# Constant products on TensorE ahead of and inside the banded attention of a fused two-block transformer

**Trace summary.** How to read it: one execution, slowest core, us unless ns; L and a number is a source line. 1 busy time by engine, 2 the same in 40 slices (tenths; PEclk the granted TensorE clock), 3 DMA queues, 4 the chain that set the end, 5 groups by cost and what they waited for, 6 DMA issues and landing times. The chain is left out here.

```text
span 904.3 us, 14432 instructions; the slowest of 8 cores (898.9 to 904.3 us)
## 1 busy us (share of the span) xinstructions
PE 850.5 (94%) x5716; PEld 721.5 (80%) x5716; DVE 562.8 (62%) x1009; ACT 447.9 (50%) x838; POOL 10.7 (1%) x17
## 2 busy tenths in 40 slices
PE   4999999898999989999999999987999999979996
PEld 4866887887989789999999888777999999833332
DVE  5654656648656578998888764377777777450001
ACT  6552324336645446654666644476666665331220
POOL 1000200000000000000000000000000000000000
PEclk9999999959999999999999999988999999967998
DMA  8826502306365225667666552209997777797995
GB/s 266 240 73 121 122 24 87 102 18 220 119 194 176 71 94 187 210 211 210 211 219 205 178 165 95 72 23 298 335 325 230 234 234 234 232 331 236 335 329 173
DMA packets 49826, 168.21 MB, mean 186 GB/s; under 512 B 6320, under 2 KB 9984, under 8 KB 49760
## 3 DMA queue, kind: packets, MB, share of 16 engines
q1 hardware_dynamic: 48704, 163.93, 56.1%
q0 software_dynamic: 1056, 3.36, 2.8%
HBM read 165.43 MB, written 1.84 MB: 185 GB/s over the span
## 5 line engine op out<-in xcount | busy, mean ns | idle before, releaser
L1715 DVE TENSOR_TENSOR w_lo<-raw,w_hi 128x1024 fp32r<-128x1024 f32 x177 | 216.4, 1229 | 25.2 <-ACT w_hi L1267 23.4
L1267 ACT ACTIVATE w_hi<-raw 128x1024 fp32r<-128x1024 f32 x177 | 184.7, 1049 | 58.9 <-PE ps L774 33.3
L713 PE MATMUL ps<-h_x,w_hi 128*128 128x448 f32 (+1 forms) x624 | 197.9, 380 | 5.8 <-DVE h_x L2170 3.8
L715 PE MATMUL ps<-h_x,w_lo 128*128 128x224 f32 (+1 forms) x624 | 165.0, 264 | 0.0
L713 PE MATMUL ps<-a_x,w_hi 128*128 128x448 f32 x448 | 142.8, 378 | 1.2 <-DVE a_x L1748 0.6
L713 PEld LDWEIGHTS ps<-h_x,w_hi 128*128 128x128 f32 x624 | 120.5, 193 | 14.8 <-issue 4.0
L715 PEld LDWEIGHTS ps<-h_x,w_lo 128*128 128x128 f32 x624 | 122.9, 197 | 0.0
L715 PE MATMUL ps<-a_x,w_lo 128*128 128x224 f32 x448 | 117.9, 263 | 0.0
L713 PE MATMUL ps<-mid_x,w_hi 128*128 128x384 f32 x352 | 103.6, 367 | 2.2 <-DVE mid_x L2187 2.2
L713 PEld LDWEIGHTS ps<-a_x,w_hi 128*128 128x128 f32 x448 | 83.9, 187 | 10.0 <-issue 1.9
L715 PE MATMUL ps<-mid_x,w_lo 128*128 128x192 f32 x352 | 89.1, 253 | 0.0
(11 more groups left out here) (319 smaller groups left out, 1324.3 us busy)
## 6 DMA issues: line engine op xcount, KB each, us to landing
raw<-in_weights SPq DMA_DIRECT2D x195, 512.0 KB, 4.6
raw_more<-in_weights SPq DMA_DIRECT2D x55, 512.0 KB, 9.1
raw_last<-in_weights SPq DMA_DIRECT2D x30, 512.0 KB, 13.5
raw_token<-in_weights SPq DMA_DIRECT2D x16, 512.0 KB, 14.2
raw_hidden<-in_weights SPq DMA_DIRECT2D x9, 512.0 KB, 11.9
band_bias<-bias_rows POOLq DMA_DIRECT2D x1, 1536.0 KB, 18.1
h<-in_x_past SPq DMA_DIRECT2D x2, 576.0 KB, 13.3
mem_f<-in_mem_f SPq DMA_DIRECT2D x1, 1024.0 KB, 9.5
```

Source lines behind the costliest of these rows:

```text
L713: mm(ps[:, o % 4, 0:2 * n].rearrange("p (a n) -> p a n", a=2), w_hi[:, t % RING, s], both(k), start=first, stop=False, skip_group_check=True)
L715: return mm(ps[:, o % 4, 0:n], w_lo[:, t % RING, s], x_hi[:, k, c0:c0 + n], start=False, stop=last, skip_group_check=True)
L1267: A_(w_hi[:, t % RING, :], raw_tile(t), ACT.Copy).then_inc(w_hi_ready, 1)
L1715: V.tensor_tensor(w_lo[:, t % RING, :], raw_tile(t), f32(w_hi[:, t % RING, :]), ALU.subtract)\
```

**Starting point.**

| what | value |
|---|---|
| times of 2 runs | 907.72 and 1028.59 us |
| profiled execution | 906.09 us; span of its slowest core 904.3 us |
| span of the 8 cores | 898.9 to 904.3 us, mean granted clock 0.951 to 0.958 |
| TensorE busy in the span | 850.5 us (94%) |
| scores of the band, L1212 | x16, mean 594 ns |
| transposes of the band, L1222 | x16, mean 435 ns |
| values of the band, L1233 | x64, mean 328 ns |
| first and last L1233 start | 806.7 and 817.8 us |
| 802 to 804 us | PE busy 1.91 of 2.00, DVE 1.93, granted clock 0.50, DMA share 0.97 |
| 808 to 810 us | PE busy 2.00 of 2.00, DVE 0.97, granted clock 0.50, DMA share 0.99 |
| 836 to 850 us | PE busy 14.00 of 14.00, granted clock 1.00, DMA share 1.00 |
| 850 to 873 us | PE busy 22.70 of 23.00, granted clock 1.00, DMA share 1.01 |
| 873 to 894 us | PE busy 19.34 of 21.00, granted clock 1.00, DMA share 0.93 |

**Reference program.**

```python
x = first_block(x, ...)      # mixer, cross attention, MLP
# second block, layer 0: conformer convolution, SwiGLU
# second block, layer 1:
kv = rmsnorm(h, norm_kv) @ w_kv
q = (rmsnorm(h, norm_mix[1]) @ w_q).reshape(B, S, 16, 64)
# banded attention: 128-key window, 16 query heads, 4 key heads
s = einsum('bnqhgd,bnkhd->bnhgqk', qb, k_band) * 64 ** -0.5
s = where(mask, s + bias, -1e30)
m = maximum(max(s), sink)
p = exp(s - m); probs = p / (sum(p) + exp(sink - m))
h = h + einsum('bnhgqk,bnkhd->bnqhgd', probs, v_band) @ w_o
h = h + swiglu_ffn(rmsnorm(h, norm_ffn[1]), w_up, w_down)
return rmsnorm(h, norm_final)
```

**Change tried.** Where the stage `band_q` has ended on TensorE, two products of the identity with 512 constant columns are added, ahead of the wait for `turn_read`. Each of the loop's 13 steps gets one more of 128 columns at its head. All write bank `TOK_BANK[0]`, which ScalarE has read by then, and nothing reads what they write. `BANK` is 512, `P` is 128, `BAND_UNITS` is 8, and `cst` and `ident` are float32.

```diff
             pe.wait_ge(acc_read, ATT_AFTER["band"])
             token_groups("band_q", q_own, lambda c: pe.wait_ge(own_ready, OWN_Q + c // GROUP_N + 1))
 
+            def idle_product(n):
+
+                mm(ps[:, TOK_BANK[0], 0:n], ident, cst[:, 0:n], start=True, stop=True, skip_group_check=True)
+
+            for _ in range(2):
+                idle_product(BANK)
             pe.wait_ge(turn_read, 2)
             for s in range(BAND_UNITS + 5):
+                idle_product(P)
                 if s < BAND_UNITS:
                     u = BAND_U0 + s
                     kv, pair = s // 2, s % 2
```

**Effect.** The edit cost 0.56% of the run time.

The changed kernel takes 915.28 us (median of 26 runs, 910.49 to 924.36), the kernel before 910.69 us (median of 25). The ratio is 1.0056 with a 95% interval of 1.0039 to 1.0074, so the change costs 5.1 us (3.6 to 6.7). The direction is the opposite of the forecast, and the time lies above the range. The forecast was also counted from 906.1 us, which is 4.6 us under the median of its own kernel, so of the 14.3 us between 901.0 us and the measured time 4.6 us are the base and the rest is what the change did other than forecast. The profiled execution before (906.09 us) was near the shortest of its kernel, the one after (916.92 us) slightly above its median, so the two spans differ by more than the change costs; I therefore read stretches counted from the first score of the banded attention, on all 8 cores.

The account below looks back on a forecast made before the run. The prediction took the DMA stream to set the end, with only its 5.9 us gap winnable; with 0.8 us of that taken as not won, 906.1 - 5.1 = 901.0 us, range 897.0 to 909.0 us.

Parts of the forecast that it names:

- The two long products fit into the wait for VectorE.: Idle stretch between last turned query part and first score: two added products of about 0.85 us each fit there.
- If they keep the clock at 1.00 ... the attention ends some 6 us earlier.: Banded attention: at clock 1.00, VectorE paces steps at about 1.1 us instead of TensorE at about 2.2 us.
- What a held clock gives: Attention about 6 us shorter, and first output products, at half clock until about 822.5 us, about 1.7 us less.
- 811 us for the first free slot: After the attention: slots come free at about 811 us instead of 818.6 us, before the DMA queue runs dry.
- A short one of about 0.2 us.: Each of the 13 attention steps: one added short product, about 0.2 us, estimated from 512-column products at either clock.
- forecast pace of 1.1 us: Attention steps at clock 1.00: paced by VectorE at about 1.1 us instead of by TensorE at about 2.2 us.
- The end is set by the DMA stream, and only its gap can be won.: Kernel end: 5.9 us of DMA idle from 816 to 826 us, 0.8 us not won; 906.1 - 5.1 = 901.0 us.
- The other side: Attention: clock falls anyway, 13 products of about 0.43 us, 4 to 5 us show, 910.5 us; no separate chance given.
- fully busy from 808 us on: Attention before the change: TensorE counts as fully busy from 808 us, yet the clock stays at 0.50.

**Why the prediction was wrong.**

The main cause of the slowdown: in the later steps of the attention the step products (one of 128 columns at the head of each of the 13 steps) stand on a chain that TensorE sets, and the clock falls inside the attention all the same, so most of them there run at 1.2 GHz at 0.73 us each. With the two long products (512 columns, ahead of the attention) and the step products of the last 8 steps only, the kernel was slower than before by a factor of 1.0070 (1.0037 to 1.0103) and the attention took 22.0 us instead of 18.3 us; with the two long products and no step product the factor was 0.9986 (0.9960 to 1.0011) and the attention 18.0 us; with step products in the first 5 steps only it was 1.0008 (0.9990 to 1.0026) and 18.5 us. The whole change gave 1.0056 (1.0039 to 1.0074) and 21.4 us.

- **"The two long products fit into the wait for VectorE."** Right. They took 0.94 us each (0.85 forecast) and ended 0.42 us before VectorE was done; alone they cost nothing that can be measured.
- **"If they keep the clock at 1.00 ... the attention ends some 6 us earlier."** This step failed first. The products kept it for the start only: the clock fell on all 8 cores, 2.7 to 13.2 us after the first score. In the slowest core it fell where TensorE was busy 1.02 us of 2.00 us, since it waited 1.04 us for the first values' input. But in the core where it fell first, TensorE had counted as busy for 3.00 of the 3.00 us before, with step products and scores, so filling the waits was not enough either. The Trainium skill ("TensorE: Matmul & The Clock Gate", Part 1: The HAM clock gate) says that the monitor's window runs free of the kernel and that the turning point, there of the rise, therefore varies by about 500 ns from run to run. The traces agree that it varies and show far more of it for the fall: the same instructions met it at moments 10.5 us apart on the cores of one execution. Why some cores held the clock longer is not shown.
- **What a held clock gives.** It was over-priced as well. The prediction took the steps before the change as paced by TensorE at about 2.2 us, but that held for the middle of the attention only. For its first 6 to 7 us VectorE sets the pace, at 0.86 us for each of the first steps, at full clock with the long products alone and at half clock in the kernel before, so full clock there gains little: with the long products alone the fall came 2.9 to 5.1 us after the first score, and the attention took 18.0 us instead of 18.3 us. In the chain of the kernel before, TensorE's own pieces behind the first values product make 4.4 + 5.0 = 9.4 us at 0.50, so an estimate of what twice the clock could save there is 4.7 us, without any filler product. With the step products it came to nothing: on the core that held the clock for 13.2 us the attention still took 19.2 us, and with step products of 256 columns, which held it to the end of the attention on 4 cores, 18.8 us. A late step was 1.24 us there, half of it the product, against 1.22 us at half clock without one. How long the attention takes at full clock without step products was not measured. The prediction's 811 us for the first free slot doesn't follow from its own 6 us either, which put the first output product at 818.6 - 6 = 812.6 us.
- **"A short one of about 0.2 us."** Mis-sized by a factor of two: 0.42 us at full clock, 0.73 us at half (0.43 us forecast). It was estimated from a 512-column product, but a product of 128 columns is two weight loads (median 189 ns each) and two matmuls (275 ns), and its 0.42 us at full clock are nearly half of the 0.94 us of one of 512 columns. TensorE's part of a full step at 1.00 is 0.42 + 0.52 for the score + 0.22 for the transposes + 0.39 for the values = 1.55 us; even with a product of 0.2 us it would be 1.33 us, so the forecast pace of 1.1 us set by VectorE was out of reach in those steps even with the clock held.
- **"The end is set by the DMA stream, and only its gap can be won."** The gap is the time in which the DMA engines stand idle because no slot comes free. Gap and end did grow together, roughly: by 3.8 and 2.7 us with the change, with the step products alone by 7.5 and 7.3 us, while the attention grew by 7.4 us. But no run shows the gap as a limit of its own. The last tile's transfer is itself released by TensorE, and TensorE's own work behind that point (19.06 us) is almost as long as the transfer (20.4 us); after the change, 5 of 8 chains ended without a DMA, while with the step products alone all 8 still ended on that tile. Whether an attention that ends several microseconds earlier would win only the gap stays open, as no kernel had one.
- **The other side.** The prediction named it: the clock falls, 4 to 5 us of the products show, 910.5 us against 906.1 us. That is a loss of 4.4 us, and 5.1 us were measured. It lay outside the range that the prediction gave, and that its size came so close is partly luck, since each product cost more (0.73 us for 0.43 us) and fewer of them showed. What spoke for it lay in the trace before, where a busy TensorE did not lift the clock. The prediction overstated this as "fully busy from 808 us on", for TensorE is busy only 1.13 us of 2.00 us from 812 to 814 us; yet from 814 to 818 us it counts as busy throughout. The Trainium skill ("Trainium Kernel Development and Optimization", Performance Expectations) warns that matmul busy time is a bad metric for how close a kernel is to its roofline, since matmuls are pipelined. The trace shows that it does not tell the clock either: with TensorE busy 2.00 us of 2.00 the clock stood at 0.50 from 816 to 818 us. The wait in the trace before (stretch, length, busy and count of TensorE, its weight loads, VectorE, ScalarE and GpSimd, granted clock, DMA share, GB/s):
```profile
812.00:814.00 2.00, 1.13 (x11) 0.67 (x10) 1.51 (x9) 1.29 (x6) 0.00 (x0) 0.50 0.97 338
```

Attention (3.1 us in the mean) and the first step product, which stands ahead of the first score (0.42 us), make 3.5 us of the 5.1 us. The spans of the single cores bear this out, in comparable runs: their mean over the 8 cores is 903.6 us in 34 runs of the kernel before and 906.9 us in 24 runs of the change, 3.3 us more, while the slowest core grew by 4.2 us (908.9 to 913.1 us). So about 0.9 us comes from cores that differ more (10.7 us between fastest and slowest before, 12.8 us after). The last 0.9 us up to 5.1 us is not shown, and lies within the interval of 3.6 to 6.7 us; the runs behind these means were not taken side by side.

**What to carry to other kernels.**

Work that is only there to keep TensorE's clock must be priced in the stage where it stands, at the lower clock too: place it where TensorE waits for another engine, not in steps whose chain is TensorE's own. Take its price from a row of that very shape, not by scaling columns. Before counting on a faster clock, see which steps of the stage TensorE sets; and where several cores must all finish, a clock held on some of them wins nothing.

**What was not expected of the hardware.**

- With the change, the moment of the fall sets how long the attention takes on a core. It came 2.7 to 13.2 us after the first score within one execution, and the attention took 19.2 us on the core where it came last and 23.7 us where it came first. Where the fall met none of the steps that TensorE sets, it did not matter: with the long products alone it came at moments 2.2 us apart, and the attention was one and the same on all cores, to 0.02 us.
- The clock can fall a second time soon after it has risen: 33 to 37 us after the first score, for 3.4 to 6.8 us, on 4 of 8 cores with the change. On core 7 this made 40 matmuls of the gated projection take 11.55 us instead of 8.64 us.
- The first score started between 795.0 and 808.0 us over all profiled executions (798.0 us in the mean of the 8 cores before, 799.8 us with the change, 803.6 us with the step products alone), though up to there the kernels differ only in the added products. Why it does was left open, and it is the reason for counting from the first score.
